# Diagonal matrices in place of mixing and normalising ahead of the transposes of attention weights

**Trace summary.** How to read it: one execution, slowest core, us unless ns; L and a number is a source line. 1 busy time by engine, 2 the same in 40 slices (tenths; PEclk the granted TensorE clock), 3 DMA queues, 4 the chain that set the end, 5 groups by cost and what they waited for, 6 DMA issues and landing times.

```text
span 1943.4 us, 24210 instructions
## 1 busy us (share of the span) xinstructions
PE 1907.2 (98%) x8964; PEld 1540.4 (79%) x8964; DVE 1029.7 (53%) x1506; ACT 636.5 (33%) x959; POOL 288.8 (15%) x219
## 2 busy tenths in 40 slices
PE   8999999999999999999999999999989999999997
PEld 6888888777888888887888888877657888888885
DVE  5444477674644442347545442269984644442345
ACT  5323222245323222224323222234573332222222
POOL 2000001212300000224000000173243200000225
PEclk9999999999999999999999999999999999999998
DMA  5323323233223332322322332231101323322321
GB/s 175 108 86 103 102 93 109 77 99 93 87 87 100 105 97 97 109 76 92 110 90 88 111 104 94 96 111 66 54 1 44 108 86 108 97 97 97 108 76 54
DMA packets 56731, 179.59 MB, mean 92 GB/s; under 512 B 12145, under 2 KB 12145, under 8 KB 56657
## 3 DMA queue, kind: packets, MB, share of 16 engines
q1 hardware_dynamic: 54656, 173.69, 27.7%
q0 software_dynamic: 928, 3.02, 0.5%
q10 hardware_dynamic: 1088, 2.10, 0.3%
HBM read 175.04 MB, written 3.15 MB: 92 GB/s over the span
## 4 chain that ended last, share of the span: by engine, by line
PE 91%; DVE 4%; POOL 2%; ACT 1%; issue 1%; DMA 0%; POOLq 0%; SPq 0%; DVEq 0%; ACTq 0%
PE ps L1797 57%; PE ps L1815 25%; PE ps L2246 2%; PE ps L1910 1%; POOL sumsq L1276 1%; POOL square L1274 1%; PE ps L2146 1%; PE ps L2164 1%; DVE sm L1004 0%; PE ps L2195 0%; PE ps L1825 0%; PE ps L2179 0%; PE ps L1961 0%; DVE t L529 0%; DVE t L503 0%
## 5 line engine op out<-in xcount | busy, mean ns | idle before, releaser
L1797 PE MATMUL ps<-x_hi,w_hi 128*128 128x512 f32 x1728 | 681.0, 394 | 8.7 <-ACT w_hi L356 7.6
L1797 PE MATMUL ps<-x_hi,w_lo 128*128 128x512 f32 x1728 | 673.6, 390 | 0.0
L1797 PE MATMUL ps<-x_lo,w_hi 128*128 128x512 f32 x1728 | 673.4, 390 | 0.0
L364 DVE TENSOR_TENSOR w_lo<-raw,w_hi 128x1024 fp32r<-128x1024 f32 x310 | 397.3, 1297 | 409.0 <-ACT w_hi L356 403.1
L356 ACT ACTIVATE w_hi<-raw 128x1024 fp32r<-128x1024 f32 x322 | 332.3, 1050 | 340.4 <-PE ps L1815 293.6
L1797 PEld LDWEIGHTS ps<-x_hi,w_hi 128*128 128x128 f32 x1728 | 325.0, 188 | 82.0 <-ACT w_hi L356 7.6
L1797 PEld LDWEIGHTS ps<-x_lo,w_hi 128*128 128x128 f32 x1728 | 325.1, 188 | 68.4 <-issue 2.4
L1797 PEld LDWEIGHTS ps<-x_hi,w_lo 128*128 128x128 f32 x1728 | 324.9, 188 | 68.6 <-DVE w_lo L364 0.8
L1815 PE MATMUL ps<-act_hi,w_hi 128*128 (+1 forms) x720 | 280.3, 389 | 0.0
L1815 PE MATMUL ps<-act_hi,w_lo 128*128 (+1 forms) x720 | 280.1, 389 | 0.0
L1815 PE MATMUL ps<-act_lo,w_hi 128*128 (+1 forms) x720 | 280.1, 389 | 0.0
(11 more groups left out here) (357 smaller groups left out, 1312.9 us busy)
## 6 DMA issues: line engine op xcount, KB each, us to landing
raw<-in_weights SPq DMA_DIRECT2D x322, 512.0 KB, 3.3
h<-in_xT ACTq DMA_DIRECT2D x4, 512.0 KB, 6.9
out<-result SPq DMA_DIRECT2D x4, 512.0 KB, 3.0
p_raw<-in_pT POOLq DMA_DIRECT2D x2, 512.0 KB, 4.0
scratch_u<-u_sc SPq DMA_DIRECT2D x1, 512.0 KB, 6.6
u_grp<-scratch_u SPq DMA_DIRECT2D x1, 512.0 KB, 4.1
scratch_y<-y_grp SPq DMA_DIRECT2D x2, 256.0 KB, 3.1
y_ch<-scratch_y SPq DMA_DIRECT2D x1, 512.0 KB, 3.6
```

What stands on the lines that cost most here:

```text
L364: dve.tensor_tensor(w_lo[:, slot], raw[:, slot], w_hi[:, slot].bitcast(F32), SUB)\
L1797: last = pe.matmul(ps[:, bank], w[:, slot, k], x[:, k], start=(k == 0 and part == 0), stop=(k == KD - 1 and part == 2))
```

**Timings so far.**

| | before |
|---|---|
| median of 3 runs | 1944.99 us (1944.96 to 1948.79) |
| the profiled execution, its time | 1945.2 us |
| its span | 1943.4 us |
| TensorE busy | 1907.2 us, 98% |
| VectorE busy | 1029.7 us, 53% |
| ScalarE busy | 636.5 us, 33% |
| GpSimd busy | 288.8 us, 15% |
| mean granted TensorE clock | 0.997 |

**Reference program.**

```python
# dsa_mixer, per block of 128 queries: 8 heads share a latent of 128, 128 keys chosen per query
score = jnp.einsum('bqhs,bqh->bqs', jax.nn.relu(score), wh)        # visible keys only
_, idx = lax.top_k(score, topk)                                    # topk = 128
s = jnp.einsum('bqhr,bqkr->bqhk', ql, c_sel) * (C_HEAD_DIM ** -0.5)
pr = jax.nn.softmax(jnp.where(sel_ok[:, :, None, :], s, -jnp.inf), axis=-1)
ctx = jnp.einsum('bqhk,bqkr->bqhr', pr, c_sel)

# diff_attention, 4 heads, each with two maps of 64 dimensions
s = jnp.einsum('bqhjd,bshjd->bhjqs', qb, k) * (D_HEAD_DIM ** -0.5)
a = jax.nn.softmax(jnp.where(visible, s, -jnp.inf), axis=-1)
attn = a[:, :, 0] - lam * a[:, :, 1]
o = jnp.einsum('bhqs,bshe->bqhe', attn, v)
# then rms_norm(o, head_norm) * (1.0 - lam_init)
```

**Change tried.** Of a differential unit, the two maps now stay apart. TensorE turns them by two matmuls that accumulate in one bank: the first map against the identity, the second against a diagonal matrix that holds the mixing factor of each query. Both maps of a latent unit are turned by a matmul against a diagonal of the reciprocal sums. GpSimd builds the diagonals (identity times a column, 128x128), one for a differential unit and two for a latent one, and no longer normalises; VectorE no longer mixes. Five of the selection steps stand earlier. The order on ScalarE and TensorE of a few pieces beside the groups changes too.

```diff
@@ -86,9 +86,9 @@
 C_HIGH = {23: 0, 27: 1, 31: 2}
 D_TILES = {29: 0, 30: 1, 31: 2, 32: 3, 33: 4}
 LAST_TILES = (5, 6, 7)
-SELECTS = {4: 1, 6: 1, 7: 5, 8: 5, 9: 4, 10: 4, 11: 4, 12: 3, 13: 4, 14: 4}
-GROUP_SELECTS = {12: 2, 13: 2, 14: 2, 15: 2, 16: 1, 17: 1, 18: 1, 19: 1, 20: 1, 22: 1, 23: 1, 24: 1,
-                 25: 1, 26: 1, 27: 1}
+SELECTS = {4: 1, 6: 1, 7: 5, 8: 5, 9: 5, 10: 5, 11: 5, 12: 4, 13: 5, 14: 4}
+GROUP_SELECTS = {12: 1, 13: 1, 14: 1, 15: 1, 16: 1, 17: 1, 18: 1, 19: 1, 20: 1, 22: 1, 23: 1, 24: 1,
+                 25: 1, 26: 1}
 STEPS = ROUNDS + 2
 DVE_AHEAD = 6
 
@@ -244,6 +244,7 @@
         q_idx = over("q_idx", [P, 2, T], free_lo)
         w_uq = over("w_uq", [P, 2, 4 * P], free_lo + 4096)
         w_qidx = over("w_qidx", [P, 2, 2 * P], free_lo + 8192)
+        diag = over("diag", [P, 4, P], free_lo + 8192)
         w_uk = over("w_uk", [P, 4 * P], free_lo + 10240)
         w_uv = over("w_uv", [P, 4 * P], free_lo + 12288)
         kept = [over(f"kept{m}", [P, (m + 1) * QB], a)
@@ -330,7 +331,7 @@
             "w_loaded", "w_gained", "sq_step", "ssq", "std", "rstd", "latent", "lam", "const",
             "qidx_done", "qidx_read", "weight_done", "weight_read", "index_done", "relu_done",
             "index_step", "sel_step", "dv_turned", "dv_read", "scores", "masked", "exp", "mix_step",
-            "mixed", "turned", "turned_copied", "pv", "c_prep", "c_prep_read", "c_recip", "c_normed",
+            "turned", "turned_copied", "pv", "c_prep", "c_prep_read", "c_recip", "diag",
             "c_hi", "c_lo", "d_raw", "d_step", "d_std", "d_rstd", "d_scaled", "d_turned",
             "d_hi", "d_lo", "part", "part_added")}
 
@@ -881,6 +882,10 @@
 
             return j if j < 4 else j % 2
 
+        def diags_before(u):
+
+            return min(u, D_UNITS) + 2 * max(0, u - D_UNITS)
+
         def od_part_bank(t):
 
             return (2, 0)[(t - LAST_TILES[0]) % 2] if t in LAST_TILES else 0
@@ -1010,7 +1015,6 @@
 
                 if not 0 <= u < D_UNITS:
                     return
-                keys = keys_of(u)
                 s, t = 2 * u, 2 * u + 1
                 dve.wait_ge(od_s["exp"], t + 1)
                 dve.reciprocal(job[:, 3, t:t + 1], job[:, 2, t:t + 1]).then_inc(od_s["mix_step"], 1)
@@ -1018,10 +1022,6 @@
                 dve.scalar_tensor_tensor(out=job[:, 3, s:s + 1], in0=job[:, 2, s:s + 1],
                                          scalar=sc[:, LAM, 2:3], in1=job[:, 3, t:t + 1],
                                          op0=MULT, op1=MULT).then_inc(od_s["mix_step"], 1)
-                dve.wait_ge(od_s["mix_step"], 2 * u + 2)
-                one, two = sm[s % len(sm)][:, 0:keys], sm[t % len(sm)][:, 0:keys]
-                dve.scalar_tensor_tensor(out=one, in0=two, scalar=job[:, 3, s:s + 1], in1=one,
-                                         op0=MULT, op1=ADD).then_inc(od_s["mixed"], 1)
 
             def c_recip(u):
 
@@ -1110,8 +1110,8 @@
                     mask(k)
                 mix(k - 1)
                 c_recip(k - 1)
-                if k - 2 in D_TURNS:
-                    for i in D_TURNS[k - 2]:
+                if k - 1 in D_TURNS:
+                    for i in D_TURNS[k - 1]:
                         d_low(i)
                 select(GROUP_SELECTS.get(k, 0))
                 if k == D_UNITS + 4:
@@ -1332,9 +1332,27 @@
             pool.wait_ge(od_s["sq_step"], 3)
             pool.tensor_tensor(sm[0][:], sm[0][:], sm[1][:], ADD).then_inc(od_s["sq_step"], 1)
 
+            def diagonal(u):
+
+                if u == 0:
+                    pool.wait_ge(od_s["qidx_done"], 2)
+                if u >= 2:
+                    pool.wait_ge(od_s["turned"], u - 1)
+                if u < D_UNITS:
+                    pool.wait_ge(od_s["mix_step"], 2 * u + 2)
+                else:
+                    pool.wait_ge(od_s["c_recip"], u - D_UNITS + 1)
+                for s in (2 * u, 2 * u + 1)[:1 if u < D_UNITS else 2]:
+                    pool.tensor_tensor(diag[:, s % 4], ident[:],
+                                       job[:, 3, s:s + 1].to_broadcast([P, P]), MULT)\
+                        .then_inc(od_s["diag"], 1)
+
             pool.wait_ge(split_ready, first + AHEAD + DVE_AHEAD)
             for j in range(DVE_AHEAD, OD_IN + 2):
                 split_lo(pool, first, AHEAD + j)
+                for k in groups_of_chunk(j - 1):
+                    if k:
+                        diagonal(k - 1)
 
             def d_scale(i):
                 pool.wait_ge(od_s["d_rstd"], 1)
@@ -1342,12 +1360,8 @@
                 pool.tensor_tensor(blocks, blocks, stat[:, 5, NQ * i:NQ * i + NQ].unsqueeze(2)
                                    .to_broadcast([P, NQ, P]), MULT).then_inc(od_s["d_scaled"], 1)
 
-            for u in range(D_UNITS, UNITS):
-                pool.wait_ge(od_s["c_recip"], u - D_UNITS + 1)
-                for s in (2 * u, 2 * u + 1):
-                    buf = sm[s % len(sm)][:, 0:keys_of(u)]
-                    pool.tensor_tensor(buf, buf, job[:, 3, s:s + 1].to_broadcast([P, keys_of(u)]),
-                                       MULT).then_inc(od_s["c_normed"], 1)
+            for u in range(Z_GROUPS - 1, UNITS):
+                diagonal(u)
                 if 0 <= u - D_UNITS - 5 < 4:
                     d_scale(u - D_UNITS - 5)
 
@@ -1689,27 +1703,26 @@
                 if j >= 7 and (j - 7) % 3 == 0:
                     values_in((j - 7) // 3)
                 for k in groups_of_chunk(j + 1):
+                    d_out(k - 4, False)
                     turned(k - 2)
-                    d_out(k - 4, False)
                     exps(k)
                     d_out(k - 4, True)
             for k in range(Z_GROUPS, GROUPS):
+                d_out(k - 4, False)
                 turned(k - 2)
-                d_out(k - 4, False)
                 if k < UNITS:
                     exps(k)
                 d_out(k - 4, True)
+                for number in C_PREP_AT.get(k, ()):
+                    c_prep(number)
                 if k == Z_GROUPS:
                     values_in(3)
-                for number in C_PREP_AT.get(k, ()):
-                    c_prep(number)
                 if k == D_UNITS + 5:
                     act.wait_ge(od_s["d_step"], 2)
                     act.activation(stat[:, 4], stat[:, 4], ACT.Sqrt, scale=1.0 / P)\
                        .then_inc(od_s["d_std"], 1)
-                if k - 1 in D_TURNS:
-                    for i in D_TURNS[k - 1]:
-                        d_high(i)
+                for i in D_TURNS.get(k, ()):
+                    d_high(i)
                 if k in C_HIGH:
                     c_high(C_HIGH[k])
             split_hi(act, first, OD_IN + 4)
@@ -2151,18 +2164,27 @@
                     return
                 blocks = keys_of(u) // QB
                 if u < D_UNITS:
-                    pe.wait_ge(od_s["mixed"], u + 1)
                     if u >= 2:
                         pe.wait_ge(od_s["turned_copied"], u - 1)
-                    jobs = [(2 * u, 5 + u % 2)]
+                    pe.wait_ge(od_s["exp"], 2 * u + 2)
+                    pe.wait_ge(od_s["diag"], diags_before(u + 1))
+                    bank = 5 + u % 2
+                    for kb in range(blocks):
+                        cols = slice(kb * QB, (kb + 1) * QB)
+                        one, two = sm[2 * u % len(sm)], sm[(2 * u + 1) % len(sm)]
+                        pe.matmul(ps[:, bank, cols], one[:, cols], ident[:],
+                                  start=True, stop=False)
+                        last = pe.matmul(ps[:, bank, cols], two[:, cols], diag[:, 2 * u % 4],
+                                         start=False, stop=True)
                 else:
-                    pe.wait_ge(od_s["c_normed"], 2 * (u - D_UNITS) + 2)
+                    pe.wait_ge(od_s["exp"], 2 * u + 2)
+                    pe.wait_ge(od_s["diag"], diags_before(u + 1))
                     pe.wait_ge(od_s["turned_copied"], u)
-                    jobs = [(2 * u + n, 5 + n) for n in range(2)]
-                for s, bank in jobs:
-                    for kb in range(blocks):
-                        last = pe.transpose(ps[:, bank, kb * QB:(kb + 1) * QB],
-                                            sm[s % len(sm)][:, kb * QB:(kb + 1) * QB], ident[:])
+                    for s in (2 * u, 2 * u + 1):
+                        for kb in range(blocks):
+                            cols = slice(kb * QB, (kb + 1) * QB)
+                            last = pe.matmul(ps[:, 5 + s % 2, cols], sm[s % len(sm)][:, cols],
+                                             diag[:, s % 4], start=True, stop=True)
                 last.then_inc(od_s["turned"], 1)
 
             def values(u):
```

**Estimate beforehand.** The prediction took TensorE to bound the kernel where the change acts. Its stretches summed as 9 + 1 + 6, less 1 for entries, to 15 us more, 1960; it predicted 1959 us, between 1951 and 1966.

**Effect.** Slower: a run takes 0.76% more time than it did.

The kernel after takes 1961.37 us (median of 4 runs, 1960.83 to 1961.85) against 1945.76 us (4 runs) of the kernel before in the same comparison: 15.6 us more, ratio 1.0076 with a 95% interval of 1.0064 to 1.0088. Slower, well clear of the measurement.

A forecast was written before the change was run, and what follows sets the result against it.

The forecast's parts named there:

- The price of a product: TensorE's turns of attention weights: a plain product costs two transposes, 0.11 us per instruction, so 200 more instructions add 22 us.
- The idle time that swallows part of it: TensorE's idle time: perhaps 1 us of the first stretch's added 10 falls into it, and most of the middle's 6.
- Where it falls: Three stretches from 1310 to 1490 us: added work of 10, 6 and 6 us, leaving 9, 1 and 6 after idle time.
- The relief of VectorE: Middle stretch: VectorE falls by 6.5 us and four mixes, shortening the chain there; in the first, steps and mixes cancel.
- The entry into a turn: TensorE's switch into transposes costs some 0.15 us, which 32 turns may give back in part: 1 us less.
- The rival: Diagonals' products at a transpose's price add only 4.4 us; VectorE's 8 us leave the middle stretch: 1941 us; faster: chance 0.03.

**Why the prediction was right, and where its steps were off.**

The main cause of the outcome is added work on TensorE, which was the limit already. Every transposition of attention weights became one or two plain fp32 products: 120 records became 320, at a pace of 0.11 us each. With the products alone taken back to transposes, and diagonals, order and selection steps left as in the kernel after, the time was 1945.48 us, beside 1946.63 of the kernel before (ratio 0.9995, 0.9985 to 1.0004). With nothing but the products put into the kernel before (120 more records) it was 1956.04 us, 9.4 us more.

- **The price of a product.** The prediction took it from eight records of the values multiplication in 0.89 us and counted 200 more at 0.11, 22 us. Measured: 200 more, two records in 0.22 us, and 23.0 us of busy time. The Trainium skill, "FP8 and Floating Point Precision", section "TensorE Precision Notes", states that true FP32 takes four passes through the array. The trace agrees: at a granted clock of 1.00, the 2.4 GHz level, eight products in 1.78 us are 534 cycles each, about four times the 128 columns, while eight transposes in 0.87 us are 261 cycles each, about two times.
- **The idle time that swallows part of it.** Forecast: about 6 of 22 us, 1 in the first stretch and 5 in the middle one, and 1 us more from cheaper entries into the turns. Measured: 8.0 of 23.0, and nothing from the entries. The total came out, 15.0 us in the mixers against 15 forecast, and 1961.4 us against 1959.
- **Where it falls.** Forecast 9, 1 and 6 us for the three stretches (input projection, up to the first output tile, from there on); measured 5.9, 5.5 and 3.6. This step failed. The first stretch got 77 records and 8.6 us more, not 10, since eleven units are turned there and not twelve, and 2.7 us of its idle time went, not 1 (0.6 of them a wait that the new order moved into the middle stretch). The middle one got 93 records and 10.7 us, not 6, since all latent units of up to three blocks are turned there; its 7.4 us of idle time filled down to 2.1, 5 us as forecast, and the rest made it longer. The last got 32 records, 3.5 us by the pace and 3.6 measured, not 6; with the latent units alone put back to transposes it took 59.8 us again, as before. The errors cancelled in the sum.
- **The relief of VectorE.** The prediction gave it a part only as idle time that gets filled, and that holds: on its own it bought nothing clear of noise. With transposes kept and VectorE relieved, the time was that of before within its interval: the waits for masks grew from 0.9 to 3.4 us, and the granted clock fell to 0.79 over 8 us. The five selection steps moved forward were counted as relief, and were none: with them moved back the kernel took 1959.42 us, not more than with them forward (1961.37), and its profile had the middle stretch 1.4 us shorter.
- **The entry into a turn.** The prediction hoped for 1 us back from the cost of switching into transposes. Nothing came: the first product behind the scores takes 0.20 us extra, the first transpose took 0.15. Behind an output tile neither took anything extra, so it is a cost of what follows the scores, whatever the kind; why the scores bring it was not tested.
- **The rival.** That products run at a transpose's price, for 1941 us, is out: eight transposes took 0.87 us and eight products against diagonals 1.78 in the same place of the kernel.

The agreement to 2 us is partly luck: the split was off in all three stretches. And in the profiled execution, 1.25 us of the difference came from before the mixers, where the granted clock was 0.57 from 424 to 428 us after 2 us of idle time and 1.00 in the profile of before. This is not the change's doing: of the six profiles, the two with a clock of 1.00 there (the kernel before, and the one with transposes in the new order) have their first scores at 1319.4 to 1319.5 us, and the four with 0.57 or 0.70 at 1320.6 to 1320.8, among them the kernel before with only its transposes made products. The runs of the kernel before spread over more than that (1944.9 to 1948.5); that they do so for this cause was not shown.

**What to carry to other kernels.**

Folding a scaling into a transposition by a diagonal matrix removes a pass on another engine, but in this kernel's fp32 it pays with a product at twice a transpose's time (0.22 us against 0.11), and mixing two maps pays four times. Do it only where TensorE idles for longer than the added products: here it idled 11.6 us in the mixers, 8.0 of them could be filled, and 23 us of work went in. Before relieving an engine, ask whether the one that waits for it has idle time, and count the idle time of that stretch: it is the most that the relief can bring. And place the added work by the program, unit by unit, before giving it to stretches of the trace.

**What the runs showed of the hardware.**

- A plain fp32 product of 128 columns stands as two records and takes 0.22 us; a transpose of the same block is one record and 0.11 us. The records' own durations hide it (283 ns against 287 ns): only the chain or the busy sums show it.
- The 0.15 to 0.20 us that the first matmul of a turn takes extra stands behind scores and not behind an output tile: a turn of eight products took 1.98 us there and 1.78 here.
- Short idle times of TensorE can cost more than themselves. Idle time of 1.41 us behind one of 0.49, in the kernel after with its latent units put back, was followed by three microseconds at a granted clock of 0.50, the 1.2 GHz level. In the kernels before and after, the same 2 us of idle time at 418 to 424 us was followed by a clock of 1.00 in one profile and 0.57 in the other. The Trainium skill, "TensorE: Matmul & The Clock Gate", section "What's actually happening", says that the gate is set by how busy the array has recently been and that its observation is not aligned with the kernel's start; these two profiles are in line with it, since equal idle time ended in different clocks.
